# Output projection: the residual as a scale on ACT and an add on POOL, with three smaller moves in the stages before it

### Which function is being tuned?

```python
def reference(x, ...):                       # x: (8, 2048, 2048) f32
    xn = rms_norm(x, g_pre_mix)
    q, k, v, u = split(xn @ w_in)            # 1024, 256, 256, 1024 columns
    attn = sliding_window_attention(rotary(q), rotary(k), v, sinks)   # window 128, 16 heads
    z = gelu(s5_ssm(u, ...))                 # 64 groups of 16 channels, 64 complex states
    ssm = z * sigmoid(z @ w_glu + b_glu)
    mix = concat([rms_norm(attn, g_attn_out), rms_norm(ssm, g_ssm_out)]) @ w_o
    h = x + rms_norm(mix, g_post_mix)
    return h + rms_norm(swiglu(rms_norm(h, g_pre_ffn)), g_post_ffn)
```

### What was edited?

Six things change. DVE's `residual` goes: ACT scales Ab in place by 1/rms, half by half, at the end of out_rstd, and POOL adds x. out_gain, h_rstd and the store of h now wait for POOL's count `g_xr`. POOL's `prep_c` of the SSM stage is issued one operation a half slot instead of three, and starts one slot earlier. GLU's first three steps run their first four of eight matmuls before the second half of the weights is waited for. The first out_gain waits for its own gain vector alone, and the second vector is loaded behind the first row of x. Wo is scaled one piece a step over 16 steps instead of two over 8. POOL asks for the first FFN weights in slot 57 and behind the last slot.

```diff
 def glu(n, cs=range(8)):                                  # PE
-        te.wait_ge(d_glu, 32)
+        te.wait_ge(d_glu, 16)
+    if n == 0 and cs[-1] == 7:
+        te.wait_ge(d_glc, 80)
...
+                    if n == 0:
+                        for m in range(3):
+                            glu(m, range(4))
+                    glu(n, range(4 if n < 3 else 0, 8))
 def out_gain(S):                                          # DVE
     if S == 0:
-        ve.wait_ge(d_gp, 32)
+        ve.wait_ge(d_gp, 16)
     if cb in (0, 2) and tt >= 1:
-        ve.wait_ge(v_xr, 4 * tt - 2 + cb // 2)
+        ve.wait_ge(g_xr, 2 * tt - 1 + cb // 2)
-def residual(tt, h):                                      # DVE
-    ve.wait_ge(a_hr, 5 * tt + 2)
-    ve.wait_ge(d_xr[tt % 2], 16 * (tt // 2 + 1))
-    stt(out=xr[:, hs], in0=Ab[:, hs], scalar=sc(26 + tt % 2), in1=xr[:, hs], op0=ALU.mult,
-        op1=ALU.add).then_inc(v_xr, 1)
-                for c in (2 * n - 40, 2 * n - 39):
-                    if 0 <= c < 16:
-                        wo_gain(c)
+                if 0 <= n - 15 < 16:
+                    wo_gain(n - 15)
 def out_rstd(tt):                                         # ACT
     ...
+    se.wait_ge(a_hr, 7 * tt + 2)
+    for h in range(2):
+        hs = slice(1024 * h, 1024 * h + 1024)
+        act(out=Ab[:, hs], in_=Ab[:, hs], func=AF.Copy, scale=r).then_inc(a_hr, 1)
 def h_rstd(tt):
-    se.wait_ge(v_xr, 4 * tt + 3)
+    se.wait_ge(g_xr, 2 * tt + 2)
+def residual(tt):                                         # POOL
+    xr = xrs[tt % 2]
+    ge.wait_ge(d_xr[tt % 2], 16 * (tt // 2 + 1))
+    for h in range(2):
+        hs = slice(1024 * h, 1024 * h + 1024)
+        ge.wait_ge(a_hr, 7 * tt + 3 + h)
+        ge.tensor_tensor(out=xr[:, hs], in0=Ab[:, hs], in1=xr[:, hs], op=ALU.add).then_inc(g_xr, 1)
 # POOL, SSM stage
-    if S == PREP_C[b][0]:
-        prep_c(b, half % 2)
+    if 0 <= half - 8 * (b - 2) < 6:
+        prep_c(b, half - 8 * (b - 2))
 # POOL, output projection
     if z - 1 in SC and z - 1 >= 48:
         select(SC[z - 1])
+    if S >= 4 and S % 4 == 0:
+        residual(S // 4 - 1)
+    if S == 57:
+        load_raw(0)
+load_raw(1)
+residual(15)
 # SP, slot 0 of the output projection
     dma(out=gpm[:, :], in_=gvecs[1:2, :].partition_broadcast(128)).then_inc(d_gp, 16)
-    dma(out=gpf[:, :], in_=gvecs[2:3, :].partition_broadcast(128)).then_inc(d_gp, 16)
     load_res(0)
+    dma(out=gpf[:, :], in_=gvecs[2:3, :].partition_broadcast(128)).then_inc(d_gbc, 16)
     load_res(1)
```

More of the change, by code:

```diff
@@ L405, in build_nc @@
              "si", "dn", "ep")]
-        g_kz, g_tab, g_prep, g_rb, g_sq, g_sel, g_ep = [
-            sem("g_" + n) for n in ("kz", "tab", "prep", "rb", "sq", "sel", "ep")]
+        g_kz, g_tab, g_prep, g_rb, g_sq, g_sel, g_xr, g_ep = [
+            sem("g_" + n) for n in ("kz", "tab", "prep", "rb", "sq", "sel", "xr", "ep")]
         block = st.enter_context(nc.Block())
@@ L546, in zconv, with glu @@
                     m.then_inc(p_zc, 1)
-            def glu(n):
+            def glu(n, cs=range(8)):
                 tb, e8 = divmod(n, 8)
-                if n == 0:
+                if n == 0 and cs[0] == 0:
                     te.wait_ge(a_zg, 16)
                     te.wait_ge(a_pe, 128)
-                    te.wait_ge(d_glu, 32)
+                    te.wait_ge(d_glu, 16)
+                if n == 0 and cs[-1] == 7:
+                    te.wait_ge(d_glc, 80)
                 if n >= 3:
                     te.wait_ge(a_th, n - 2)
-                for c in range(8):
+                for c in cs:
                     m = mm(ps[:, (0, 1, 4)[n % 3], :], lhsT=wglu[c // 4][:, c % 4, e8 * 128:(e8 + 1) * 128],
                            rhs=zT[tb // 2][:, c, (tb % 2) * 512:(tb % 2) * 512 + 512], start=(c == 0), stop=(c == 7))
-                m.then_inc(p_gl, 1)
+                if cs[-1] == 7:
+                    m.then_inc(p_gl, 1)
             def sumsq(n):
@@ L731, in tensor_program @@
                         scores(SC[z])
-                    glu(n)
+                    if n == 0:
+                        for m in range(3):
+                            glu(m, range(4))
+                    glu(n, range(4 if n < 3 else 0, 8))
                     for k in AVZ.get(z, ()):
@@ L1095, in row_sum @@
                 ve.tensor_reduce(out=sc(24 + tt % 2), in_=sc(16 + 4 * (tt % 2), 4), axis=AX.X, op=ALU.add).then_inc(v_xr, 1)
-            def residual(tt, h):
-                hs = slice(1024 * h, 1024 * h + 1024)
-                ve.wait_ge(a_hr, 5 * tt + 2)
-                ve.wait_ge(d_xr[tt % 2], 16 * (tt // 2 + 1))
-                ve.wait_ge(v_ab, 4 * tt + 4)
-                xr = xrs[tt % 2]
-                stt(out=xr[:, hs], in0=Ab[:, hs], scalar=sc(26 + tt % 2), in1=xr[:, hs], op0=ALU.mult,
-                    op1=ALU.add).then_inc(v_xr, 1)
             def h_norm(tt):
-                ve.wait_ge(a_hr, 5 * tt + 5)
+                ve.wait_ge(a_hr, 7 * tt + 7)
+                if tt == 0:
+                    ve.wait_ge(d_gbc, 32)
                 if tt >= 1:
@@ L1184, in hidden @@
                     ve.wait_ge(d_hs[0], 128)
-                    ve.wait_ge(v_xr, 64)
+                    ve.wait_ge(v_xr, 32)
                 if U == 45 and n == 0:
@@ L1324, in vector_program @@
                 attention(z)
-                if tt >= 0 and cb == 1:
-                    residual(tt, 0)
                 out_gain(S - 1)
@@ L1330, in vector_program @@
                     row_sum(tt)
-                if tt >= 0 and cb == 1:
-                    residual(tt, 1)
                 if tt >= 0 and cb == 3:
@@ L1340, in vector_program @@
             xcomb(0, (4,))
-            residual(15, 0)
-            residual(15, 1)
             for i in range(4):
@@ L1574, in out_rstd @@
                 r = sc(26 + tt % 2)
-                se.wait_ge(v_xr, 4 * tt + 1)
+                se.wait_ge(v_xr, 2 * tt + 1)
                 act(out=r, in_=sc(24 + tt % 2), func=AF.Ln, bias=sva[:, 1, tt:tt + 1]).then_inc(a_hr, 1)
-                se.wait_ge(a_hr, 5 * tt + 1)
+                se.wait_ge(a_hr, 7 * tt + 1)
                 act(out=r, in_=r, func=AF.Exp, scale=-0.5).then_inc(a_hr, 1)
+                se.wait_ge(a_hr, 7 * tt + 2)
+                for h in range(2):
+                    hs = slice(1024 * h, 1024 * h + 1024)
+                    act(out=Ab[:, hs], in_=Ab[:, hs], func=AF.Copy, scale=r).then_inc(a_hr, 1)
             def h_rstd(tt):
                 m2, r2 = sc(28 + tt % 2), sc(30 + tt % 2)
-                se.wait_ge(v_xr, 4 * tt + 3)
+                se.wait_ge(g_xr, 2 * tt + 2)
                 if tt >= 1:
@@ L1585, in h_rstd @@
                 act(out=hn[:, :], in_=xrs[tt % 2][:, :], func=AF.Square, scale=RSD, accum_out=m2).then_inc(a_hr, 1)
-                se.wait_ge(a_hr, 5 * tt + 3)
+                se.wait_ge(a_hr, 7 * tt + 5)
                 act(out=r2, in_=m2, func=AF.Ln, bias=epsb[:, 0:1]).then_inc(a_hr, 1)
-                se.wait_ge(a_hr, 5 * tt + 4)
+                se.wait_ge(a_hr, 7 * tt + 6)
                 act(out=r2, in_=r2, func=AF.Exp, scale=-0.5).then_inc(a_hr, 1)
@@ L1787, in tab, with prep_c @@
                 ge.tensor_tensor(out=y[:, :], in0=y[:, :], in1=k[:, :], op=ALU.subtract).then_inc(g_tab, 1)
-            def prep_c(b, part):
+            def prep_c(b, op):
                 q0 = 4 * b
-                n0 = 6 * (b - 3)
+                n0 = 6 * (b - 3) + op
+                part = op // 3
                 def lk(ri, k0, nk):
@@ L1805, in prep_c @@
                 c, d = TT_[2], TT_[3]
-                n0 += 3 * part
-                if part == 0:
+                if n0 == 0:
                     ge.wait_ge(v_prep, 36)
-                    ge.wait_ge(p_so, 4 * (b - 2))
-                if n0 > 0:
-                    ge.wait_ge(g_prep, n0)
[L1812 to L1816, removed]
+                if op % 3 == 0:
+                    if n0 > 0:
+                        ge.wait_ge(g_prep, n0)
+                    ge.tensor_tensor(out=o(c, 9), in0=bc(Cf, part, 9), in1=lk(0, 8, 9), op=ALU.mult).then_inc(g_prep, 1)
+                elif op % 3 == 1:
+                    ge.tensor_tensor(out=o(d, 9), in0=bc(Cf, 1 - part, 9), in1=lk(1, 8, 9), op=ALU.mult).then_inc(g_prep, 1)
+                else:
+                    ge.wait_ge(g_prep, n0)
+                    if op == 2:
+                        ge.wait_ge(p_so, 4 * (b - 2))
+                    ge.tensor_tensor(out=oC(part), in0=o(c, 9), in1=o(d, 9),
+                                     op=ALU.add if part == 0 else ALU.subtract).then_inc(g_prep, 1)
             def rope_b(n):
@@ L1943, in gpsimd_program @@
             ge.wait_ge(d_glc, 64)
-            ge.dma_start(out=wglu[1][:, :, :], in_=glscr).then_inc(d_glu, 16)
+            ge.dma_start(out=wglu[1][:, :, :], in_=glscr).then_inc(d_glc, 16)
             ge.wait_ge(d_woc, 256)
@@ L1964, in gpsimd_program @@
                     select(SC[z - 1])
-            for U in range(44):
```

(9 more changed lines are left out.)

### What did one profiled run look like?

The page is one execution under the profiler, slowest core; times in us unless marked ns, Lnnn a source line. Parts: engine busy times, 40 slices in busy tenths (PEclk is TensorE's granted clock), DMA queues, the critical chain, the costliest instruction groups (busy, mean ns, idle before and its releaser), DMA issues.

```text
span 2611.6 us, 41082 instructions; the slowest of 8 cores (2593.9 to 2611.6 us)
## 1 busy us (share of the span) xinstructions
PE 2450.4 (94%) x12992; PEld 1201.4 (46%) x12992; DVE 1533.9 (59%) x2445; ACT 809.7 (31%) x1630; POOL 438.5 (17%) x630
## 2 busy tenths in 40 slices
PE   4988889877999999999999999999999999999998
PEld 2435668633444434444444444444444444444443
DVE  5566887464888777777777120017887877710003
ACT  5634433464666432222222000003222222200002
POOL 0125666531322000000000000000000000000002
PEclk9988889988999999999999999999999999999999
DMA  9617776454998777555555855537888756564447
GB/s 264 140 64 125 121 115 121 118 138 125 196 209 202 205 136 139 86 90 84 89 89 85 186 109 107 111 81 149 173 170 178 156 82 90 90 120 74 80 73 265
DMA packets 235007, 341.75 MB, mean 131 GB/s; under 512 B 163760, under 2 KB 172336, under 8 KB 213168
## 3 DMA queue, kind: packets, MB, share of 16 engines
q0 software_dynamic: 32400, 173.09, 40.9%
q1 hardware_dynamic: 202400, 166.05, 23.6%
HBM read 406.13 MB, written 63.96 MB: 180 GB/s over the span
## 4 chain that ended last, share of the span: by engine, by line
PE 75%; DVE 8%; issue 5%; DMA 5%; ACT 4%; SPq 1%; POOL 1%; DVEq 0%; POOLq 0%; ACTq 0%
PE ps L658 39%; PE ps L684 23%; PE ps L453 3%; PE ps L442 2%; PE ps L623 2%; PE ps L464 2%; DMA xt.30_72<-x 2%; PE ps L557 1%; DVE ast.24_66 L1051 1%; DVE hn.151_193 L1110 1%; DMA hnT.152_194<-hn.151_193 1%; DVE ast.25_67 L1051 1%; ACT hn.151_193 L1585 1%; SPq L1999 1%; DVE Ab.148_190 L1091 1%
## 5 line engine op out<-in xcount | busy, mean ns | idle before, releaser
L1218 DVE TENSOR_TENSOR hf.243_285<-ps,gpo.198_240 128x512 f32<-128x512 f32 x16 | 11.1, 692 | 249.9 <-ACT junk.153_195 L1633 236.6
L658 PE MATMUL ps<-hnT.152_194,wsm.160_202 128*128 128x512 bf16 x528 | 121.1, 379 | 0.0
L658 PE MATMUL ps<-hnT.152_194,wsm.161_203 128*128 128x512 bf16 x528 | 121.1, 379 | 0.0
L658 PE MATMUL ps<-hnT.152_194,wsm.162_204 128*128 128x512 bf16 x528 | 121.1, 379 | 0.0
L658 PE MATMUL ps<-hnT.152_194,wsm.159_201 128*128 128x512 bf16 x528 | 121.1, 379 | 0.0
L1633 ACT ACTIVATE ps<-ps 128x512 f32<-128x512 f32 x32 | 18.6, 582 | 293.5 <-DVE ev.184_226 L1211 142.3
L1155 DVE TENSOR_TENSOR wsm.162_204<-raw.158_200 128x1024 bf16<-128x1024 bf16 x110 | 74.9, 684 | 47.6 <-PE ps L684 47.6
L1633 ACT ACTIVATE junk.153_195<-ps 128x512 bf16<-128x512 f32 x16 | 9.6, 597 | 255.7 <-PE ps L684 255.7
L658 PEld LDWEIGHTS ps<-hnT.152_194,wsm.159_201 128*128 128x128 bf16 x528 | 51.8, 98 | 62.7 <-issue 0.8
L658 PEld LDWEIGHTS ps<-hnT.152_194,wsm.161_203 128*128 128x128 bf16 x528 | 51.7, 98 | 62.3
L658 PEld LDWEIGHTS ps<-hnT.152_194,wsm.160_202 128*128 128x128 bf16 x528 | 51.7, 98 | 62.3
(11 more groups left out here) (1453 smaller groups left out, 6171.1 us busy)
## 6 DMA issues: line engine op xcount, KB each, us to landing
raw.155_197<-w_gate POOLq DMA_DIRECT2D x22, 1024.0 KB, 10.3
raw.156_198<-w_up POOLq DMA_DIRECT2D x22, 1024.0 KB, 10.3
raw.158_200<-w_gate POOLq DMA_DIRECT2D x22, 1024.0 KB, 10.8
raw.157_199<-w_up POOLq DMA_DIRECT2D x22, 1024.0 KB, 10.6
woscr<-w_o POOLq DMA_DIRECT2D x16, 512.0 KB, 7.1
xr.146_188<-x SPq DMA_DIRECT2D x8, 1024.0 KB, 6.5
xr.147_189<-x SPq DMA_DIRECT2D x8, 1024.0 KB, 6.4
hscr<-xr.146_188 SPq DMA_DIRECT2D x8, 1024.0 KB, 5.2
```

Source lines behind the costliest of these rows:

```text
L658: mi = mm(ps[:, (2 + p) % 8, :], lhsT=lhs[:, c, :], rhs=rhs[:, c, :], start=(c == 0), stop=(c == 7))
```

### How fast was the old version?

| | before |
|---|---|
| time, median of 3 runs | 2611.91 us (2611.5 to 2614.52) |
| the profiled execution's own time | 2613.16 us |
| its span, slowest core (core 7) | 2611.6 us |
| busy: PE, DVE, ACT, POOL | 94%, 59%, 31%, 17% |
| 640 to 858 us (output projection beside attention) busy: PE, DVE, ACT, POOL | 199.6, 179.5, 140.7, 63.6 us of 218 |
| 490 to 607 us (GLU) busy: PE, DVE, ACT, POOL | 89.3, 72.4, 67.5, 39.6 us of 117 |

### Faster or slower?

The kernel now needs 1.1% more time.

The kernel became slower: 2641.4 us (median; three of the four runs lie between 2640.82 and 2641.54) against 2611.7 us, a ratio of 1.0112 with a 95% interval of 1.0092 to 1.0132. The times given for the experiments are those of the profiled executions, beside 2641.26 us for the changed kernel and 2613.16 us before.

What follows compares the result with a forecast made beforehand. The prediction took the output projection's loop through DVE and ACT, not TensorE, to set the pace. Its terms, +21 handover, +5 last rows and -12 gains, gave +14 us: 2626 us, range 2604 to 2641.

Steps and rivals of the forecast that it cites:

- the loop from DVE over ACT to TensorE: Output projection: residual, gain of column block 0, row maximum, exponential, then next scores set the 19.16 us row; its first half lengthens.
- TensorE does not set the pace: Output projection: the row's loop runs through DVE and ACT, and PE idled 1.27 us before the next scores.
- The handover's price: Output projection, residual's start to gain: 1.81 us becomes 3.6 us through ACT and POOL, 1.8 us more a row.
- 1.8 us more in each of about 12 rows: +21 us: Output projection, rows with attention: the longer handover from ACT through POOL to the gain adds 21 us in all.
- The last rows: End of the output projection: the same handover and POOL's late request for the first FFN weights may cost 5 us more.
- The mechanism of the late weights: Last rows: POOL asks for the first FFN weights only behind a residual; part of the 5 us there.
- The gains: GLU's first halves about -3 us, first gain without second vector -3.5 us, Wo scaling and SSM pieces -5 us; 12 together.
- The way to the other side: Output projection: handover through POOL hidden, 12 rows save 21 us, about 2580 us in all; faster given 0.18.

### Why was the prediction right in direction and too small by half?

The main cause of the loss is the handover in the output projection: the gain of the next row, the row maximum behind it on DVE, the exponential and TensorE's next scores now wait until ACT has scaled and POOL has added, and that wait also drops TensorE's clock. A row between rows 1 and 12 took 21.95 us instead of 19.08, 31.5 us in eleven steps; with scale and add cut into quarters, and each gain waiting for its own quarter alone, it took 19.36.

- The forecast was 2626 us, 14 us slower; 2641.4 was measured, 29.7 slower. The direction was right, and the time came out at the upper edge, 0.4 us outside the range of 2604 to 2641.
- That the loop from DVE over ACT to TensorE lengthens the row when its first step takes longer was right. With the residual back on DVE, and the smaller moves kept, rows took 19.06 us and the kernel 0.992 of the time before; with quarters, and the time from the start of the scale to the gain down from 3.76 to 2.24 us, they took 19.36. The premise that TensorE does not set the pace held only up to the scores: behind them, before the change, it idled 0.41 us in 13.8.
- The handover's price was forecast as 1.8 us a row, from 1.15 us for ACT's half and 2.3 us for POOL's. They took 1.14 and 2.36 us, and with TensorE's clock held up the row was 1.75 us longer than before. This step was right.
- The step that failed is the product "1.8 us more in each of about 12 rows: +21 us". It took the added wait as the whole cost and TensorE's speed behind the wait as given. TensorE's wait went from 1.27 to 3.11 us, and behind it the granted clock was 0.51 for 3.4 us, where before it stood at 1.00. The slow matmuls delayed the gain of column block 2 and so the rest of the loop. That happened in 75 of 88 row steps; the 13 with as long a wait and the clock at 1.00 took 20.95 us. Eight extra matmuls a row, put into the wait, brought the clock back to 1.00 and the row from 21.95 to 20.83 us: 1.12 us a row, 12.3 us in eleven rows, was the term left out.
- The last rows were forecast at +5 us and lost 11.0 by row 15. The mechanism of the late weights was named; DVE waited 4.97 us for them, and asking for them four slots earlier took 4.8 us off the last three rows. The rest is mostly the same handover, which the forecast did not count row by row: the step from row 12 to row 13, where the weights play no part, grew by 1.9 us, and with the weights early and the clock at 1.00 the two steps behind it grew by 2.2 and 1.3.
- The gains were forecast at 12 us and came to 14.4 us by the first row's sum (10.5 with the smaller moves alone), of about the forecast size. By stages (medians of the cores), 2.3 us came by the end of GLU's first three steps (3 forecast), 3.8 between the last GLU matmul and the first row's sum, where the gain's vector is waited for (3.5 forecast), and 8.3 in the SSM stage and the rest of GLU (5, forecast without a row). These are differences of single executions, and no run took one of the moves alone.
- The way to the other side, that the handover would be hidden and the row become shorter, did not come: DVE stood idle 4.18 us before the gain in the row shown. DVE lost 3.0 us of work a row (2.9 forecast), and no row became shorter by it.
- 3.2 us more were lost between row 15 and the end. The last row's residual is also handed over through POOL, and the FFN's first units wait for what follows it, but with the smaller moves alone this stretch was 1.5 us longer as well; it was not isolated and stays open.

### What carries over to other kernels?

Taking work off a busy engine pays only if the work lies on the loop that sets the pace and the new path is no longer than the old one: follow one row through its waits, from the freed buffer to the next use. When a buffer passes through slower engines, cut it so that the first consumer waits for its own piece only; here that gave back 2.6 of 2.9 us a row with the same work. When a change lengthens a wait of TensorE, price the matmuls behind it at the lower clock as well, and look at the granted clock of that stretch rather than at the stage's mean.

### What did the runs show of the hardware?

- Of 88 row steps with a wait of about 3.1 us (2.7 in the first), 75 had a stretch of matmuls at a granted clock of 0.51 behind it, 3.4 us long in the row shown, and took 22.2 us; 13 stayed at 1.00 and took 20.95. Waits of 1.27 and 1.55 us were followed by 1.00. Over the eleven rows the mean reads only 0.93, which hides that the loss sits on the loop.
- Extra matmuls in a wait can shorten a row: eight of them kept the clock at 1.00 and took 1.12 us off each row.
- POOL's f32 add took 2.36 us for 1,024 elements a partition; four adds of 512 took 4.95 us against 4.65 for two of 1,024, so halving the pieces cost 0.3 us a row in all, and ACT's four scales 2.56 against 2.19.
